# Two-layer hybrid decoder on eight cores: W_in loaded in 13 column blocks, five of its eight row chunks early, and two buffers for three attention tiles

## The chip, the cores and the metric

The kernel runs on the 8 cores of one Trainium2 chip. Each core takes 2 of the 16 sequences and runs the same program on its own rows; the cores exchange nothing. The time is the device time in microseconds (us) of the slowest core. Engine names are those of the profile: PE is TensorE, DVE is VectorE, ACT is ScalarE, POOL is GpSimd, SP is SyncE. Loads and stores of activations go through SP's DMA queue. Weights go through POOL's, since they are cast from float32 to bfloat16 on the way.

## What is computed

Two layers, each on rows of 1024 values:

```python
h = rms_norm(x, g_pre)
q_h, f_h, i_h, z_h, q_a, k_a, v_a, z_a = split(h @ w_in)   # 6400 columns
o_h = rms_norm(hgrn2(q_h, f_h, i_h, lb), g_head) * silu(z_h)   # 8 heads, state 128x128
o_a = sliding_window_attention(rotary(q_a), rotary(k_a), v_a, sinks) * silu(z_a)
y = concat([o_h, o_a]) @ w_out
x = x + rms_norm(y, g_post)
```

The columns of `w_in` are, in order, q_h, f_h, i_h and z_h (1024 each), q_a (1024), k_a and v_a (128 each) and z_a (1024). `hgrn2` is a gated linear recurrence over chunks of 64 rows with a running state. The attention looks back over 128 rows, with 16 query heads on 2 key heads.

## The kernel before

A core holds 32 tiles of 128 rows: 16 for its first sequence (tiles 0 to 15) and 16 for its second (16 to 31). A layer has two phases.

Phase A goes over the 32 tiles. `tile_load` brings x and the rotary table through SP. `tile_chains` normalises, transposes to xT and forms the 13 column blocks of `h @ W_in` (`proj`, lines 499 to 505: 8 matmuls of 128x512, one for each chunk c of 128 rows of W_in, into one of three banks pj in turn). Each block goes through ACT, DVE and POOL to the gates (gate_h, gate_a), to kt, qt, Vb, qa and kdup. Between the forget logits and the rest stands a chain: ACT writes tE and tL, POOL multiplies tE by LB, ACT takes its logarithm, POOL subtracts to tF, and PE sums tF over rows with `tri` into bank pb. `tile_core` runs the recurrence (banks pc0, pc1; A_bf holds the masked scores) and then the attention, for two key heads g and two halves pr, so four groups: scores of the previous 128 rows into bank pb, exponential to PTp (ACT), scores of the current rows into the same bank pb, exponential to PTc, 8 products with V into pms, then den, rden and 4 products into O_bf on DVE. Last, O_bf is transposed to OT and stored. The tiles are emitted as load of ti+2, chains of ti+1, core of ti.

Phase B goes over the 32 tiles again, with W_out (16 chunks of 128 rows, 1024 columns): 32 matmuls a tile, a norm, and POOL's addition of x.

The weights share one buffer. W_in is chunks 0 to 7 of 6400 columns each; W_out overlies the first 16384 of these columns, so it touches chunks 0 to 2 and leaves chunks 3 to 7 free. Before, all of the buffer has one key `'W'`, and one group of 32 DMAs of 128x1600 (lines 432 to 437) loads W_in on one semaphore: the first matmul of a layer waits for all 32, and in layer 1 the group waits until the last matmul of phase B has read W_out.

At the start of a layer SP waits for everything before it (`drain`, line 408), then loads the parameters and the first two x tiles. DVE forms LB with two reciprocals of 128x1024.

What an engine does next is decided at build time. `_schedule` (lines 146 to 222) plays all operations through a rough cost model and lets each engine take, of its first ten ready operations, the one that could start first. A group of DMAs counts there as

```python
return 0.06 * len(recs), 2.5 + tot / 150e3
```

that is 0.06 us of the issuing engine for each DMA. `flush` then writes one fixed instruction list for each engine, with semaphore waits (line 255) ahead of the operation that needs them. So a waiting instruction holds everything behind it on its engine. All instructions are emitted from line 268; rows of the profile are told apart by their tiles.

Of the kernel before, what the change touches and what calls it, by code (L numbers as in the profile page):

```python
# [9 lines left out]
F32 = mybir.dt.float32  # L10
BF16 = mybir.dt.bfloat16
# [265 lines left out]
def build_program(n_layers=2, n_seq=2, n_tiles=16, dbg=None):  # L277
# [27 lines left out]
    with ExitStack() as es:  # L305
        P = Prog(nc, es)
# [12 lines left out]
        tF2 = sb("tF2", [128, 512], F32)  # L319
# [17 lines left out]
        A_bf = sb("A_bf", [128, 4, 128], BF16)  # L337
        o_sb = sb("o_sb", [128, 512], F32)
# [3 lines left out]
        PTp = sb("PTp", [128, 4, 128], BF16)  # L342
        PTc = sb("PTc", [128, 4, 128], BF16)
        oa_tmp = sb("oa_tmp", [128, 4, 64], F32)
# [58 lines left out]
        pjrot = [0]  # L403

        for l in range(n_layers):
# [26 lines left out]
            fns = []  # L432
            for c in range(8):
                for j in range(4):
                    fns.append(lambda e, c=c, j=j: e.dma_start(out=Win[:, c, j * 1600:(j + 1) * 1600],
                                                              in_=w_in[l, c * 128:(c + 1) * 128, j * 1600:(j + 1) * 1600]))
            P.dma_group('pool', ag_w, fns, writes=['W'])
# [12 lines left out]
            def tile_chains(ti):  # L450
                if True:
# [127 lines left out]
            def tile_core(ti):  # L579
                if True:  # L580
# [47 lines left out]
                    for hg in range(2):  # L628
                        gs = slice(hg * 512, (hg + 1) * 512)
                        for hh in range(4):  # L630
# [3 lines left out]
                        P.emit('dve', lambda e: e.tensor_tensor(out=A_bf[:], in0=pc[0][:].rearrange("p (a t) -> p a t", a=4),  # L634
                                                                in1=tribf[:].unsqueeze(1).broadcast_to([128, 4, 128]), op=ALU.mult),
                               reads=['pc0', 'tribf'], writes=['A_bf'], banks=['pc0'])
                        for hh in range(4):
                            hd = hg * 4 + hh
                            P.emit('pe', lambda e, hh=hh, hd=hd: e.matmul(pc[1][:, hh * 128:(hh + 1) * 128], lhsT=A_bf[:, hh, :], rhs=Vb[:, hd * 128:(hd + 1) * 128],
                                                                         start=(hh == 0), stop=False, skip_group_check=True),  # L640
                                   reads=['A_bf', K_Vb], writes=['pc1'], banks=['pc1'])
# [5 lines left out]
                        for ch in range(2):  # L647
                            rows = slice(ch * 64, (ch + 1) * 64)
                            for hh in range(4):
# [3 lines left out]
                                       reads=[K_kt, K_Vb, 'A_bf'], writes=['pc0'], banks=['pc0'])  # L653
# [30 lines left out]
                    for g in range(2):  # L684
                        for pr in range(2):
                            prow = slice(pr * 64, (pr + 1) * 64)
                            rq = qaT[prow, 4 * g:4 * g + 4, :]
                            blocks = ([(KTp, kktp, mprev, 'mprev', 0, PTp, 'PTp', VAp, kvap)] if T > 0 else []) + [(KT, kkt, mcur, 'mcur', 1, PTc, 'PTc', VA, kva)]
# [54 lines left out]
            P.dma_group('pool', ag_w, fns, writes=['W'])  # L743
# [8 lines left out]
            def b_compute(ti):  # L752
# [9 lines left out]
                for h in range(2):  # L762
                    PB, kpb = banks2[h]
                    for c in range(16):
                        P.emit('pe', lambda e, c=c, h=h, OL=OL, PB=PB: e.matmul(PB[:], lhsT=OL[:, c, :], rhs=Wout[:, c, h * 512:(h + 1) * 512], start=(c == 0), stop=(c == 15)),
                               reads=kols + ['W'], writes=[kpb], banks=[kpb])
# [85 lines left out]
```

How the kernel before makes its waits and increments, by code:

```python
                def body(eng):  # L262
                    for it in queues[e]:
                        if it[0] == 'w':
                            eng.wait_ge(self.sem[it[1]], it[2])
                        else:
                            name, a, k = it[1]
                            getattr(eng, name)(*a, **k).then_inc(self.sem[it[2]], it[3])
```

## Time and profile before

| what | us |
|---|---|
| median of 2 timed runs (3960.49 to 3961.58) | 3961.04 |
| the profiled execution, its own time | 3955.6 |
| its span, from first to last instruction, slowest core | 3953.5 |
| PE busy | 3161.6 (80%) |
| DVE busy | 2067.7 (52%) |
| ACT busy | 2097.4 (53%) |
| POOL busy | 1113.3 (28%) |

In the page's 40 slices the DMA engines are nearly idle except in slice 0, in slices 17 to 20 and in the last four. PE's busy share is 7 or 8 tenths in phase A (slices 1 to 16 and 21 to 35), 9 tenths or more in phase B, and 0 in the first slice. The chain that ended last is 65% PE, 11% DVE, 9% issue, 6% ACT, 3% POOL and 3% DMA. The spans of the eight cores are 3942.6 to 3953.5 us at a mean granted clock of 0.88.

### The profile page before, as it was taken

The page shows a single profiled execution, that of the slowest core. Times are in us where ns is not written, and L with a number is a line of the kernel's source. Part 1 is how long each engine was busy: PE and PEld are TensorE (multiplying, and loading weights), DVE is VectorE, ACT ScalarE, POOL GpSimd, SP SyncE. Part 2 cuts the span into 40 slices and gives each one's busy share as a digit, 9 for nine tenths or more (in the row PEclk, how much of TensorE's full clock was granted, in tenths as well). Part 3 has the DMA queues.
Part 4 walks back from the last instruction along what each step waited for, and adds up shares of the span by engine and source line. Part 5 has one row for each costly group of instructions (what it writes and reads, how often), then busy time and mean ns, then how long its engine had stood idle before and what let it go on. Part 6 is the DMA issues. An engine that isn't in the chain of part 4 may idle for free.

```text
span 3953.5 us, 67058 instructions; the slowest of 8 cores (3942.6 to 3953.5 us)
## 1 busy us (share of the span) xinstructions
PE 3161.6 (80%) x19232; PEld 1609.0 (41%) x19232; DVE 2067.7 (52%) x5325; ACT 2097.4 (53%) x4857; POOL 1113.3 (28%) x1135
## 2 busy tenths in 40 slices
PE   0788888888788888869908888888888888888798
PEld 0344444444444444434404444444444444444343
DVE  2456555555566666632224565655555666666222
ACT  0555666565566666632205566566656666666222
POOL 1322222222222222213313222222232222223133
PEclk9988888888889889969959888888889998998699
DMA  9000000000000000057690000000000000001576
GB/s 162 20 16 19 23 23 23 23 23 23 23 23 23 23 23 23 17 118 225 217 166 18 23 23 15 20 23 23 23 23 23 23 23 23 23 23 26 136 226 194
DMA packets 72072, 212.48 MB, mean 54 GB/s; under 512 B 17056, under 2 KB 17696, under 8 KB 71712
## 3 DMA queue, kind: packets, MB, share of 16 engines
q1 hardware_dynamic: 57888, 173.59, 14.1%
q0 software_dynamic: 13824, 34.61, 5.7%
q8 instruction: 163, 2.67, 0.3%
q14 instruction: 197, 1.61, 0.1%
HBM read 175.66 MB, written 67.11 MB: 61 GB/s over the span
## 4 chain that ended last, share of the span: by engine, by line
PE 65%; DVE 11%; issue 9%; ACT 6%; POOL 3%; DMA 3%; another core or an unknown queue 1%; DVEq 0%; SPq 0%; ACTq 0%; POOLq 0%
PE pj L268 38%; PE pb L268 9%; PE pc L268 9%; PE pms L268 5%; PE ptr L268 3%; DVE O_bf L268 3%; DVE tR L268 2%; POOL tF L268 2%; DMA cs<-c_cs 2%; DVE tS L268 2%; DVE S_bf L268 1%; ACT PTc L268 1%; ACT PTp L268 1%; ACT tE L268 1%
## 5 line engine op out<-in xcount | busy, mean ns | idle before, releaser
L268 PE MATMUL pj<-Wbuf,xT 128*128 128x512 bf16 x6656 | 1556.4, 383 | 141.6 <-DMA Wbuf<-w_in 56.0
L268 PEld LDWEIGHTS pj<-Wbuf,xT 128*128 128x128 bf16 x6656 | 640.7, 101 | 833.6 <-issue 264.2
L268 POOL TENSOR_TENSOR tE<-tE,LB 128x512 f32<-128x512 f32 x128 | 162.3, 1268 | 1319.9 <-PE ptr L268 575.9
L268 ACT ACTIVATE junk<-pc 128x128 bf16<-128x128 f32 (+1 forms) x576 | 180.3, 313 | 297.6 <-PE pc L268 183.3
L268 PE MATMUL pb<-qaT,kT 64*128 64x512 bf16 x496 | 228.4, 461 | 135.1 <-ACT PTp L268 59.6
L268 ACT ACTIVATE tZ<-tZ 128x512 f32<-128x512 f32 x512 | 320.2, 625 | 16.8 <-ACT tZ L268 0.8
L268 DVE TENSOR_TENSOR tZ<-pj,tZ 128x512 f32<-128x512 f32 x128 | 88.1, 689 | 446.6 <-ACT tZ L268 303.7
L268 DVE SCALAR_TENSOR_TENSOR O_bf<-pms,rden,gate_a 128x64 bf16<-128x64 f32 x1024 | 286.3, 280 | 62.3 <-DVE O_bf L268 2.2
L268 DVE TENSOR_TENSOR tR<-pj,cs 128x256 f32<-128x256 f32 (+1 forms) x768 | 265.8, 349 | 95.0 <-PE ptr L268 64.9
L268 POOL TENSOR_TENSOR qa<-tR 128x256 bf16<-128x256 f32 x256 | 205.8, 804 | 344.3 <-DVE tR L268 343.2
L268 ACT ACTIVATE PTc<-pb 128x512 bf16<-128x512 f32 x256 | 152.9, 597 | 189.4 <-PE pb L268 127.4
L268 ACT ACTIVATE OT<-ptr 128x1024 bf16<-128x1024 bf16 x128 | 130.4, 1019 | 217.0 <-PE ptr L268 214.7
L268 POOL TENSOR_TENSOR gate_h<-tZ,ghead_b 128x512 bf16<-128x512 f32 x128 | 163.0, 1274 | 263.1 <-DVE tZ L268 262.9
L268 PE MATMUL pms<-Vaug,PTp 128*128 128x65 bf16 x960 | 142.3, 224 | 102.4 <-DVE O_bf L268 102.3
L268 POOL TENSOR_TENSOR tF<-tE,tL 128x512 f32<-128x512 f32 x128 | 162.4, 1268 | 207.2 <-ACT tE L268 132.6
L268 ACT ACTIVATE tZ<-pj 128x512 f32<-128x512 f32 x256 | 152.7, 596 | 111.0 <-PE pms L268 47.4
L268 DVE TENSOR_TENSOR tS<-pc,S 128x512 f32<-128x512 f32 x256 | 175.6, 686 | 63.2 <-PE pc L268 59.8
L268 ACT ACTIVATE PTp<-pb 128x512 bf16<-128x512 f32 x240 | 142.5, 594 | 112.2 <-PE pms L268 70.7
L268 DVE SCALAR_TENSOR_TENSOR tL<-pj,tL 128x512 f32<-128x512 f32 x128 | 88.1, 688 | 202.6 <-PE pms L268 149.2
L268 PE MATMUL pj<-ident,xn 128*128 128x128 bf16 x512 | 74.9, 303 | 149.1 <-DVE xn L268 145.4
L268 DVE SCALAR_TENSOR_TENSOR O_bf<-pc,rstdh,gate_h 128x128 bf16<-128x128 f32 x512 | 177.5, 347 | 22.2 <-ACT rstdh L268 1.5
L268 DVE TENSOR_TENSOR S<-tS,a_sb 128x512 f32<-128x512 f32 x256 | 182.3, 712 | 1.5 <-DVE O_bf L268 0.3
(107 smaller groups left out, 5449.4 us busy)
## 6 DMA issues: line engine op xcount, KB each, us to landing
xt<-x SPq DMA_DIRECT2D x108, 512.0 KB, 4.4
otd<-OT SPq DMA_DIRECT2D x64, 512.0 KB, 3.7
Wbuf<-w_in POOLq DMA_DIRECT2D x64, 400.0 KB, 51.3
O_bf<-otd SPq DMA_DIRECT2D x22, 512.0 KB, 5.6
OT<-otd SPq DMA_DIRECT2D x22, 512.0 KB, 5.6
tR<-x SPq DMA_DIRECT2D x20, 512.0 KB, 4.5
trb<-otd SPq DMA_DIRECT2D x20, 512.0 KB, 5.6
Wbuf<-w_out POOLq DMA_DIRECT2D x32, 256.0 KB, 14.3
```

Of the source, the lines that this page charges most:

```text
L268: getattr(eng, name)(*a, **k).then_inc(self.sem[it[2]], it[3])
```

## The change

Four edits. (1) W_in is loaded in 13 blocks of 512 columns (one of 256), each split in a lower part (chunks 0 to 2, 3 DMAs) and an upper part (chunks 3 to 7, 5 DMAs), each part with a semaphore of its own: 39 DMAs "lo" and 65 "hi". A matmul waits only for the part of the block that it reads. In layer 0 the lo parts of all blocks are issued first, then all hi parts. (2) The hi parts of layer 1 are emitted at the start of layer 0's phase B, and W_out writes only the keys of the lo parts. (3) A_bf, PTp and PTc get two buffers each, used in turn. (4) Three tiles that nothing used go.

```diff
-        tF2 = sb("tF2", [128, 512], F32)
-        A_bf = sb("A_bf", [128, 4, 128], BF16)
-        o_sb = sb("o_sb", [128, 512], F32)
+        A_bf2 = [sb("A_bf%d" % i, [128, 4, 128], BF16) for i in range(2)]
-        PTp = sb("PTp", [128, 4, 128], BF16)
-        PTc = sb("PTc", [128, 4, 128], BF16)
-        oa_tmp = sb("oa_tmp", [128, 4, 64], F32)
+        PTp2 = [sb("PTp%d" % i, [128, 4, 128], BF16) for i in range(2)]
+        PTc2 = [sb("PTc%d" % i, [128, 4, 128], BF16) for i in range(2)]
...
+        WBLK = [(1024, 512), (2048, 512), (3072, 512), (0, 512), (1536, 512), (2560, 512), (3584, 512), (512, 512),
+                (4096, 512), (4608, 512), (5120, 256), (5376, 512), (5888, 512)]
+        def load_w_in(l_, part):
+            rng_c = range(0, 3) if part == 'lo' else range(3, 8)
+            for bi, (c0, n_) in enumerate(WBLK):
+                fns_ = [(lambda e, c=c, c0=c0, n_=n_: e.dma_start(out=Win[:, c, c0:c0 + n_], in_=w_in[l_, c * 128:(c + 1) * 128, c0:c0 + n_])) for c in rng_c]
+                P.dma_group('pool', (ag_wlo if part == 'lo' else ag_whi)[bi], fns_, writes=['W%s%d' % (part, bi)])
...
-            P.dma_group('pool', ag_w, fns, writes=['W'])
+            load_w_in(l, 'lo')
+            if l == 0:
+                load_w_in(l, 'hi')
...
-                                   reads=[K_xT + '_%d' % c, 'W'], writes=[PJB[i]], banks=[PJB[i]])
+                                   reads=[K_xT + '_%d' % c, ('Wlo%d' if c < 3 else 'Whi%d') % WKEY[c0]], writes=[PJB[i]], banks=[PJB[i]])
...
+                            gi = (g * 2 + pr) % 2
+                            blocks = ([(KTp, kktp, mprev, 'mprev', 0, PTp2[gi], 'PTp%d' % gi, VAp, kvap)] if T > 0 else []) + [(KT, kkt, mcur, 'mcur', 1, PTc2[gi], 'PTc%d' % gi, VA, kva)]
...
-            P.dma_group('pool', ag_w, fns, writes=['W'])
+            P.dma_group('pool', ag_w, fns, writes=ALL_WLO)
+            if l + 1 < n_layers:
+                load_w_in(l + 1, 'hi')
```

Since the order on each engine comes out of `_schedule`, the edits also move instructions. Three places.

Place 1 is PE where one tile hands over to the next, in the second sequence of a layer (here between tiles 25 and 26). `pms<-Vaug,PT` are products of the attention of the older tile, `pb<-` its scores, `pj<-ident,xn` the transposes of the newer tile and `pj<-Wbuf,xT` its projections. Before:

```order
L268 MATMUL pms<-Vaug,PTc 128x65
L268 MATMUL pj<-ident,xn 128x128 x5
L268 MATMUL pb<-qaT,kT_0 128x512
L268 MATMUL pb<-mcur,ident 128x512
L268 MATMUL pj<-Wbuf,xT 128x512 x6
L268 MATMUL pms<-Vaug,PTp 128x65
L268 MATMUL pj<-Wbuf,xT 128x512 x2
```

Now:

```order
L268 MATMUL pms<-Vaug,PTc 128x65
L268 MATMUL pj<-ident,xn 128x128 x5
L268 MATMUL pj<-Wbuf,xT 128x512 x7
L268 MATMUL ptr<-ident,O_bf 128x128 x8
L268 MATMUL pj<-Wbuf,xT 128x512 x10
```

The older tile's last scores and products stood among the newer tile's projections; now they all stand ahead of them. In the first sequence (tiles 4 to 17) the order at this point was and is the second one. Now tiles 4 to 17 and 21 to 31 have one and the same order on PE; before, tiles 21 to 31 had the other.

Place 2 is ACT at the same handover, in the first sequence (end of the core of tile 9). `PTp` and `PTc` are the exponentials of the attention groups, `junk,ssq` the squares of the recurrence's output, `junk,ss` those of the next x tile. Before:

```order
L268 ACTIVATE PTc<-pb 128x512
L268 ACTIVATE junk,ssq<-pc 128x128 x3
L268 ACTIVATE PTp<-pb 128x512
L268 ACTIVATE junk,ssq<-pc 128x128
L268 ACTIVATE rstdh<-ssq 128x4
L268 ACTIVATE junk,ss<-xt 128x512
L268 ACTIVATE rstdh<-rstdh 128x4
L268 ACTIVATE PTc<-pb 128x512
L268 ACTIVATE junk,ss<-xt 128x512
L268 ACTIVATE rstd<-rstd 128x1
L268 ACTIVATE PTp<-pb 128x512
```

Now:

```order
L268 ACTIVATE PTc<-pb 128x512
L268 ACTIVATE PTp<-pb 128x512
L268 ACTIVATE junk,ssq<-pc 128x128 x4
L268 ACTIVATE PTc<-pb 128x512
L268 ACTIVATE rstdh<-ssq 128x4
L268 ACTIVATE junk,ss<-xt 128x512
L268 ACTIVATE rstdh<-rstdh 128x4
L268 ACTIVATE junk,ss<-xt 128x512
L268 ACTIVATE PTp<-pb 128x512
L268 ACTIVATE rstd<-rstd 128x1 x2
```

The exponentials of the third group (the first PTp and the second PTc shown) moved ahead of three squares and of one. On DVE one of the four products into O_bf of the third group moved behind the norm `xn`.

Place 3 is POOL in the chains of tile 31 of layer 0. Before, nothing stands between the elementwise operations. Now:

```order
L268 COPY kdup<-kdup 128x2x64
L268 DMA Wbuf<-w_in 128x512 x10
L268 TENSOR_TENSOR tE<-tE,LB 128x512
L268 DMA Wbuf<-w_in 128x512 x5
L268 TENSOR_TENSOR tF<-tE,tL 128x512
L268 DMA Wbuf<-w_in 128x512 x5
L268 TENSOR_TENSOR tL<-tL,OML 128x512
L268 TENSOR_TENSOR gate_h<-tZ,ghead_b 128x512
L268 DMA Wbuf<-w_in 128x512 x5
L268 TENSOR_TENSOR tE<-tE,LB 128x512
L268 DMA Wbuf<-w_in 128x512 x5
L268 TENSOR_TENSOR tF<-tE,tL 128x512
```

The hi loads of layer 1 stand there, not in phase B: each group may go as soon as tile 31's projection has read its block. 35 more DMAs follow: a group of 5, one of 15 ahead of the second `gate_h`, 5 and 5 around the last `qa`, and 5 behind the 16 of W_out. SP's list is the same in both kernels.

## Rows read from the trace of the kernel before

**Rows 1.** Chain that ended last, core 1: start us, us, what.
```profile
23.63 42.19 DMA cs<-c_cs
...
256.35 5.20 PE pj L268 x24
...
974.16 5.20 PE pj L268 x24
...
1081.30 3.91 PE pj L268 x18
...
1669.35 3.91 PE pj L268 x18
...
1974.25 13.52 POOL Wbuf L268 x26
1993.62 9.33 DMA x<-S
2009.06 35.88 DMA cs<-c_cs
...
2070.09 8.01 PE pj L268 x24
```
**Rows 2.** Busy time by stretch: span, PE, PEld, DVE, ACT, POOL, granted clock, DMA share, GB/s.
```profile
256.35:974.16 717.81, 601.09 (x3782) 310.41 (x3780) 420.17 (x1121) 435.32 (x980) 197.32 (x213) 0.86 0.08 22
1081.30:1669.35 588.05, 497.51 (x3241) 260.43 (x3240) 358.95 (x961) 369.99 (x840) 171.30 (x181) 0.90 0.08 22
```
**Rows 3.** Timeline, first sequence, one handover (tile 9 to 10), ACT, DVE and PE.
```profile
483.69 0.59 ACT L268 ACTIVATE PTp<-pb 128x512 bf16<-128x512 f32 x1
486.13 0.62 ACT L268 ACTIVATE junk<-xt 128x512 bf16<-128x512 f32 x1
484.42 0.58 PE L268 MATMUL pb<-qaT,kT 64*128 64x512 bf16 x1 [1.02 <-ACT PTp L268]
487.90 1.44 DVE L268 SCALAR_TENSOR_TENSOR O_bf<-pms,rden,gate_a 128x64 bf16<-128x64 f32 x4
489.26 0.74 DVE L268 TENSOR_SCALAR xn<-xt,rstd 128x1024 bf16<-128x1024 f32 x1
490.12 0.60 ACT L268 ACTIVATE PTc<-pb 128x512 bf16<-128x512 f32 x1 [1.27 <-PE pms L268]
490.86 0.21 PE L268 MATMUL pms<-Vaug,PTc 128*128 128x65 bf16 x1 [0.23 <-ACT PTc L268]
```
**Rows 4.** Timeline, POOL's weight loads: start us, us, what (three of them).
```profile
1.63 17.05 POOL L268 DMA_DIRECT2D Wbuf<-w_in  x32
1683.21 8.53 POOL L268 DMA_DIRECT2D Wbuf<-w_out  x16 [1.05 <-PE pms L268]
1974.25 16.92 POOL L268 DMA_DIRECT2D Wbuf<-w_in  x32 [1.49 <-PE pc L268]
```
**Rows 5.** Timeline, chains of tile 10: POOL, and who waits for it.
```profile
498.52 1.26 POOL L268 TENSOR_TENSOR tE<-tE,LB 128x512 f32<-128x512 f32 x1 [21.15 <-PE ptr L268]
501.35 1.27 POOL L268 TENSOR_TENSOR tF<-tE,tL 128x512 f32<-128x512 f32 x1 [1.57 <-ACT tE L268]
518.16 1.27 POOL L268 TENSOR_TENSOR gate_h<-tZ,ghead_b 128x512 bf16<-128x512 f32 x1 [2.72 <-DVE tZ L268]
519.52 0.60 ACT L268 ACTIVATE tZ<-pj 128x512 f32<-128x512 f32 x1 [0.39 <-POOL gate_h L268]
```
**Rows 6.** Timeline, DVE and PE at the start.
```profile
87.38 1.05 DVE L268 TENSOR_SCALAR xT<-pj,gpre 128x128 bf16<-128x128 bf16 x3
102.70 8.68 PE L268 MATMUL pj<-Wbuf,xT 128*128 128x512 bf16 x32 [33.79 <-DMA Wbuf<-w_in]
```
**Rows 7.** Timeline between the layers.
```profile
1990.92 2.62 POOL L268 TENSOR_TENSOR S<-S,xt 128x1024 f32<-128x1024 f32 x1
2038.54 0.63 ACT L268 ACTIVATE junk<-xt 128x512 bf16<-128x512 f32 x1 [63.26 <-DMA cs<-c_cs]
2068.03 0.28 DVE L268 TENSOR_SCALAR xT<-pj,gpre 128x128 bf16<-128x128 bf16 x1
```

More of the change, by code:

```diff
@@ L403, in build_program @@
         pjrot = [0]
+        WBLK = [(1024, 512), (2048, 512), (3072, 512), (0, 512), (1536, 512), (2560, 512), (3584, 512), (512, 512),
+                (4096, 512), (4608, 512), (5120, 256), (5376, 512), (5888, 512)]
+        WKEY = {c0: bi for bi, (c0, n_) in enumerate(WBLK)}
+        ag_wlo = [P.dma_agent("wlo%d" % i) for i in range(len(WBLK))]
+        ag_whi = [P.dma_agent("whi%d" % i) for i in range(len(WBLK))]
+        ALL_WLO = ['Wlo%d' % i for i in range(len(WBLK))]
+        def load_w_in(l_, part):
[3 more added lines that the diff above has]
+                P.dma_group('pool', (ag_wlo if part == 'lo' else ag_whi)[bi], fns_, writes=['W%s%d' % (part, bi)])
         for l in range(n_layers):
@@ L430, in build_program @@
             P.emit('act', lambda e: e.activation(out=OML[:], in_=LB[:], func=AF.Ln, scale=-1.0, bias=1.0), reads=['LB'], writes=['OML'])
[L432 to L436, printed above, removed]
-            P.dma_group('pool', ag_w, fns, writes=['W'])
+            load_w_in(l, 'lo')
+            if l == 0:
+                load_w_in(l, 'hi')
             def tile_load(ti):
@@ L629, in tile_core @@
                         gs = slice(hg * 512, (hg + 1) * 512)
+                        A_bf = A_bf2[hg]
+                        K_A = 'A_bf%d' % hg
                         for hh in range(4):
@@ L635, in tile_core @@
                                                                 in1=tribf[:].unsqueeze(1).broadcast_to([128, 4, 128]), op=ALU.mult),
-                               reads=['pc0', 'tribf'], writes=['A_bf'], banks=['pc0'])
+                               reads=['pc0', 'tribf'], writes=[K_A], banks=['pc0'])
                         for hh in range(4):
@@ L640, in tile_core @@
                                                                          start=(hh == 0), stop=False, skip_group_check=True),
-                                   reads=['A_bf', K_Vb], writes=['pc1'], banks=['pc1'])
+                                   reads=[K_A, K_Vb], writes=['pc1'], banks=['pc1'])
                         for hh in range(4):
@@ L652, in tile_core @@
                                                                                         rhs=Vb[rows, hd * 128:(hd + 1) * 128], start=True, stop=True),
-                                       reads=[K_kt, K_Vb, 'A_bf'], writes=['pc0'], banks=['pc0'])
+                                       reads=[K_kt, K_Vb, K_A], writes=['pc0'], banks=['pc0'])
                             P.emit('dve', lambda e, gs=gs: e.tensor_tensor(out=tS[:], in0=pc[0][:], in1=S[:, gs], op=ALU.add), reads=['pc0', 'S'], writes=['tS'], banks=['pc0'])
@@ L765, in b_compute @@
                         P.emit('pe', lambda e, c=c, h=h, OL=OL, PB=PB: e.matmul(PB[:], lhsT=OL[:, c, :], rhs=Wout[:, c, h * 512:(h + 1) * 512], start=(c == 0), stop=(c == 15)),
-                               reads=kols + ['W'], writes=[kpb], banks=[kpb])
+                               reads=kols + ALL_WLO, writes=[kpb], banks=[kpb])
                     P.emit('act', lambda e, h=h, PB=PB, SS=SS: e.activation(out=junk[:], in_=PB[:], func=AF.Square, accum_out=SS[:, h:h + 1]),
```

1 line of the change is left out of this document (removed).

## The prediction

> **What bounds the kernel now.** I read the chain that ended last first, then busy time by stretch, then the timelines at the places that the chain names. The chain shows four kinds of time. Phase B (two stretches) is PE back to back and is not touched. Phase A is 32 tiles a layer, and the chain repeats once a tile. In the first sequence it repeats 14 times between 256.35 and 974.16: 717.81 / 14 = 51.27 us a tile. In the second it repeats 12 times between 1081.30 and 1669.35: 588.05 / 12 = 49.00 us a tile [rows 1, 2]. The two do the same work, but the engines' fixed lists differ between them. The stretches show it: the quicker form has a granted clock of 0.90 against 0.86 and loses less of PE's time. Layer 1 repeats both. The third kind is the start: PE's first projection is at 102.70, and it waited for W_in [rows 6]. The fourth is the gap between the layers, from the loads' issue at 1974.25 to 2070.09 [rows 1].
>
> **Part 1, the start.** Before, PE waits for all 32 loads. Now it needs lo and hi of the first block only: 39 + 5 of 104 DMAs, well under half of the bytes. What is late next is xT: DVE writes its last three chunks at 87.38 to 88.43, behind the reciprocals for LB, which wait for parameters loaded through SP [rows 6]. So PE can start at 88.5 at the earliest with x landing as it does: 102.70 - 88.5 = 14.2 us. From that I take something back. The last blocks land when the whole load ends, about 103 or later, since each row of a DMA is now 512 columns and no longer 1600; the later projections of tile 0 may wait for them. If nothing of the load got slower, the gain is 14; if the load ran 20 us longer, most of it would be gone. In the other direction x itself took 42.19 us to land beside the big packets [rows 1]; were that halved, 14 to 21 more us could go, but the blocks' arrival stands against it. I take -12, with bounds 0 and -28.
>
> A page of the Trainium skill bears on this ("DMA: Bandwidth & Descriptors", section on queues, rings and completion order): each DMA engine goes round the queues that have work, a packet at a time. By that rule smaller weight packets would leave x more turns. No run here shows it yet; with it the term would lie nearer -28 and the sum 16 lower.
>
> **Part 2, between the layers.** POOL issues 32 DMAs in 16.92 us at 1974.25, and only then adds S at 1990.92; the store of S takes 9.33 us beside the loads; then SP's drain opens, parameters and x are issued until 2009.8, and x lands at 2038.5 after some 30 us in competition with W_in [rows 1, 4, 7]. From there the norm, the reciprocals and xT take until 2068.3 (29.8 us), and PE starts at 2070.09. Note that the weights were hardly last there: without any wait for them the start would be only 1.8 us earlier. What can move is when x lands. Now 39 DMAs are issued, at 16.92 / 32 = 0.53 us each: 20.6 us, so S is added 3.7 us later and the store is done about 2007. The load is 9.8 MB in place of 26.2; at the same rate (26.2 MB in about 96 us) it ends 36 us after 1975, near 2011. So x (issued near 2010 to 2013) lands with the queues nearly free. An x tile and the parameters are 2.6 MB, 10 us at that rate: 2020. Add 29.8: 2050. That is -20. Bounds: 0 if the parameters' landing is slow for another reason, and -28 if x lands 2 us after issue.
>
> **Part 3, layer 1's hi loads in tile 31 of layer 0.** 65 DMAs, and POOL holds 0.53 us for each; W_out's 16 took 8.53 [rows 4]. The scheduler counted 0.06. They stand between POOL operations that others wait for. I lay tile 31 over tile 10 [rows 5]. Ten DMAs (5.3 us) start when the second block is read, about 497.9; tE goes at 503.3, where it was 498.52 (+4.8). Five more stand ahead of tF (+5.9), and PE's sum over tF waits for it. Five more ahead of tL, which frees a bank for the fourth projection (+8.4). Ten more until the second tF (+11.7). Then 5 and 15 more until the second gate_h: 536.5, where it was 518.16 (+18.3). ACT's next tZ waits for that gate_h (519.52, 0.39 us behind it) and holds the exponentials of core 30 behind it. So core 30 and what follows end about 18 us later. The W_out loads and the last 10 delay only kdup, by some 29 us, which tile 31's core reads late enough. Phase B begins some 18 us later as well, so W_out is there. Term: +18, bounds 0 (if POOL's issue overlaps with its work) and +35 (all 65 x 0.53 us exposed).
>
> Here a rule of the Trainium skill speaks against the trace. "DMA: Bandwidth & Descriptors", on the anatomy of one DMA, calls descriptor generation small and says that many can be emitted before it shows. By that rule the term would be near 0 and the sum 18 lower. Rows 4 show 0.53 us for each of 80 DMAs, with S added only behind the last, so I stay with the rows.
>
> **Part 4, the tile handover in phase A.** Two effects. (a) In the first sequence (14 tiles a layer) ACT's exponential of the third group, which stood behind three squares at 483.69 and kept PE waiting 1.02 us, moves ahead [rows 3]. DVE has its products right up to xn, so little is gained there: the squares of x end as before (486.13 + 0.62), one of DVE's four products right before xn (1.44 us for four, 0.36 each) moves behind xn, and xn goes at 488.9 to 489.0, where it was 489.26. The last PTc (490.12) moves to about 488.7, so the products that waited for it until 490.86 go at 490.2. The projections of the next tile follow about 0.6 us earlier. 28 tiles x -0.57 = -16. (b) In the second sequence the quicker order is gone: tiles 21 to 31 now have the order of the first sequence. 51.27 - 0.57 = 50.7 against 49.00 is +1.7, x 12 x 2 = +41. Together +25. Bounds by the nearest rows: were all tiles to run at 49.00, -64; were nothing gained, +54 (24 x 2.27). The two buffers of A_bf move nothing on DVE: 0.
>
> **The sum.** -12 - 20 + 18 + 25 = +11. From the span: 3953.5 + 11 = 3964.5; the profiled execution's own time is 2.1 above its span, and the median is 5.4 above that time, so 3972.0 for the median (3961.0 + 11).
>
> **Rivals.**
> - *The two-buffer order is as quick as the old second one* (49.0 everywhere). For it: fewer waits at the handover, and the granted clock could reach 0.90. Against: DVE's products stand right up to xn in the handover [rows 3], and they are the same work. -64 - 12 - 20 + 18 = -78: 3883. Chance 0.08.
> - *Slower: the handover loses.* PE now has the scores of the fourth group (pb) ahead of the third group's 8 products, and those scores wait for PTc behind all four squares. If that exponential ends later than about 485.9 on rows 3's clock, the products, den, and xn are late, and the price is a wait such as that of 1.02 us in each of 52 tiles. Tiles of 52.2: 28 x 0.93 + 24 x 3.2 = +103, and -12 - 20 + 18: +89, 4050. By my own placing it ends near 485, less than 1 us before that point. Chance 0.08.
> - *POOL's issue is hidden* in tile 31: term 0, sum -7: 3954. The idle of POOL in a tile speaks for it, the chain through tE, tF and gate_h against. Chance 0.14.
> - *The change doesn't do what it says*: the finer blocks and the early hi loads start no projection sooner, because xT and not W_in opens each layer and x lands no earlier. For it: only 1.8 us lie between xT and the start in layer 1. Against: x waits beside 26.2 MB now. +18 + 25 = +43: 4004. Chance 0.12.
> - My forecast: 0.58.
>
> **How the numbers follow.** About 2% (79 us) is what a measurement here tells from no change. The main case has a spread of some 30 us, from the tile's bounds above all (0.5 us a tile is 26 us). Range 3925 to 4022: it holds the main case, the hidden issue and the unhelpful load; most of both outer rivals is left out. Under 3882 needs all of the first rival: 0.05. Over 4040 needs most of the second: 0.06. Within 2%: 0.89.
>
> **What would show it.** Chain repeats of 50.7 us in both sequences (right), 49 or 52 (wrong). DMA rows on POOL in tile 31, with tE about 5 us and the second gate_h about 18 us behind their places. PE's first projection near 88 in layer 0; x landing near 2020 plus the shift so far, and PE some 30 us behind it. If POOL issues a 512-column DMA in much less than 0.5 us, part 3 falls; if the chain's start still waits for W_in, part 1 does.

## The result, and the profile after

The changed kernel takes 1.0075 times as long as the one before (95% interval 1.0061 to 1.0089), about 30 us more; a second comparison gave 1.0068 (1.0050 to 1.0086). 3961.0 x 1.0075 is 3990.7 us, where 3972.0 was forecast with a range of 3925 to 4022. In many executions the cores of one die, or of both, had a clearly lower granted clock than in the others and took longer; these are left out of every ratio, and where a profile fell into one, the cores of its other die are read.

The profile read here is that of the second comparison: 3984.4 us, span 3982.9 us on core 5. Its own figures for what the table of before has: PE busy 3278.1 us (before 3161.6), DVE 2064.2, ACT 2108.0, POOL 1182.1 (before 1113.3). So PE is busy 116 us longer with the same products, and the span grew by 29.4. The spans and clocks of the cores show where to look. One of them:

```profile
core 5: 3982.9 us, clock 0.844
```

The mean granted clock is 0.843 to 0.846 on the eight cores, where it was 0.88 on every core.

To see where the time went I cut both spans at marks that occur in each of them: the 32 instructions `xn<-xt,rstd` of a layer on DVE, the last projection of the layer, and the first and last product of phase B. (Counted this way, the handover that rows 3 and 5 call tile 9 to 10 is the one from tile 7 to 8: 832 projections, eight tiles, stand ahead of it. Nothing hangs on the number.)

| stretch | before | changed | difference | forecast |
|---|---|---|---|---|
| start to xn of tile 4 | 284.0 | 266.5 | -17.5 | -12 (start) |
| tiles 4 to 17, layer 0 | 666.4 | 666.5 | +0.1 | -16 for both layers (term 4a) |
| tiles 4 to 17, layer 1 | 665.7 | 665.6 | -0.1 | in the line above |
| tiles 17 to 21 and 21 to 31, layer 0 | 202.9, 490.7 | 204.8, 512.3 | +23.5 | +41 for both layers (term 4b) |
| the same, layer 1 | 199.0, 490.2 | 204.5, 512.2 | +27.5 | in the line above |
| tile 31 to phase B, layer 0 | 105.6 | 126.7 | +21.2 | +18 (tile 31) |
| phase B and the gap to layer 1's first xn | 296.4 | 272.2 | -24.2 | -20 (gap) |
| first xn of layer 1 to tile 4 | 208.5 | 208.5 | 0.0 | 0 |
| tile 31 of layer 1 to the end | | | -1.1 | 0 |

The sum is +29.4. Three terms came out within 6 us of the forecast. The fourth, the handover, was forecast at +25 and is +51. The table compares one core with one core. The stretches of phase A hardly differ between cores, but the start, the gap and phase B differ by 3 to 8 us. By the medians over all eight cores the terms are -19.9 for the start, +50.9 for the handover (tiles 17 to 31 of both layers), +21.6 for tile 31 and -23.5 for phase B and the gap: the same picture.

**Phase A**, which answers to [rows 2]. Busy time by stretch of the changed kernel, core 5, tiles 4 to 17 and 21 to 31 of layer 0 (span, PE, PEld, DVE, ACT, POOL, granted clock, DMA share, GB/s):

```profile
266.51:933.04 666.53, 569.92 (x3510) 297.22 (x3510) 388.51 (x1042) 405.90 (x911) 183.53 (x197) 0.84 0.07 22
1137.84:1650.14 512.30, 439.00 (x2700) 229.04 (x2700) 299.15 (x802) 312.13 (x701) 139.82 (x150) 0.83 0.07 22
```

The same view of before, cut at the same tiles:

```profile
284.02:950.41 666.39, 557.61 (x3511) 287.85 (x3511) 390.12 (x1041) 404.21 (x910) 183.36 (x197) 0.86 0.08 22
1153.32:1644.03 490.71, 415.50 (x2700) 217.24 (x2700) 299.11 (x801) 308.37 (x700) 142.83 (x150) 0.90 0.08 23
```

Subtract PE's busy time from the stretch. In the first sequence PE stood idle 108.8 us before and 96.6 now: 12.2 less in 13 tiles, 0.94 a tile, more than the 0.57 that was forecast. But it is busy 12.3 us longer, for the same products (3510), at a clock of 0.84 in place of 0.86, and the stretch is as long as before to 0.2 us. In the second sequence the idle time is 75.2 before and 73.3 now, and the busy time is 23.5 longer at 0.83 in place of 0.90: the whole loss of 21.6 is there.

What PE waited for in tiles 4 to 17. Before (us in total, times, longest):

```profile
PE pb L268 <- ACT PTp L268: 19.0, 26, 1.3
PE pc L268 <- DVE A_bf L268: 13.5, 13, 1.1
PE pb L268 <- ACT rstd L268: 11.6, 13, 0.9
```

Changed:

```profile
PE pj L268 <- DVE xn L268: 18.2, 13, 1.7
PE pc L268 <- DVE A_bf L268: 14.7, 13, 1.4
PE pb L268 <- ACT rstdh L268: 11.2, 13, 1.0
...
PE pb L268 <- ACT PTp L268: 7.4, 23, 0.7
```

The wait for PTp fell from 19.0 to 7.4 us, as the change of [rows 3] promised. A wait for xn of 1.4 us a tile is new (before, 1.8 us in all 13 tiles): PE is done with the older tile earlier and finds the newer one not ready, since DVE's products stand right up to xn.

The timeline of PE behind that handover shows the clock. Changed, core 5:

```profile
475.23 3.15 PE L268 MATMUL pj<-Wbuf,xT 128*128 128x512 bf16 x7 [0.54 <-DVE xT L268]
478.17 0.97 PE L268 MATMUL ptr<-ident,O_bf 128*128 128x128 bf16 x8
```

Before, first sequence, and then second sequence (the quick order):

```profile
492.48 2.96 PE L268 MATMUL pj<-Wbuf,xT 128*128 128x512 bf16 x7 [0.54 <-DVE xT L268]
495.27 0.61 PE L268 MATMUL ptr<-ident,O_bf 128*128 128x128 bf16 x8
...
1255.89 1.66 PE L268 MATMUL pj<-Wbuf,xT 128*128 128x512 bf16 x6
```

A projection takes 3.15 / 7 = 0.45 us in the changed kernel, 0.42 before, and 0.28 in the quick order. The eight transposes behind take 0.97 against 0.61. At 2.4 GHz a projection takes 0.22 us (7.07 us for 32 in phase B), at 1.2 GHz 0.45: behind the handover the changed kernel is at the lower level for all of the seven projections and most of the transposes, while the quick order is back at the upper level after about the first of its projections.

The clock shows the same by itself: once a tile it falls to the lower level, and the orders differ in how long it stays there. Three such stretches (the clock is the third number from the end), before in the first sequence, before in the second, and changed:

```profile
481.45:495.11 13.66, 9.53 (x49) 4.14 (x50) 10.04 (x37) 5.46 (x20) 0.00 (x0) 0.50 0.01 2
...
1249.45:1256.28 6.83, 4.91 (x26) 2.06 (x24) 4.65 (x21) 2.29 (x6) 0.00 (x0) 0.50 0.01 1
...
513.04:530.11 17.07, 13.03 (x73) 6.20 (x73) 13.13 (x45) 6.27 (x21) 0.00 (x0) 0.50 0.00 0
```

On average PE is at the lower level for 14.0 us a tile in the first sequence before, for 9.5 in the quick order and for 17.0 in the changed kernel, and is busy for 9.7, 6.8 and 13.0 us of that. An estimate from these numbers: at most half of that busy time is what the lower level costs, so from before to changed up to 1.6 us a tile in the first sequence and 3.1 in the second. The busy time rose by 0.94 and 2.35, so the clock alone is enough to explain it. At the handover of the rows above, the changed kernel's clock falls at 465.25 and is back at 478.91. Around the fall PE works on short products of the recurrence and the attention, with waits of 1.08, 0.43 and 1.01 us ahead of those at 463.68, 465.68 and 468.81.

**The start** answers to [rows 6] and the first part of [rows 1]. POOL, ACT, DVE and PE of the changed kernel:

```profile
1.63 55.85 POOL L268 DMA_DIRECT2D Wbuf<-w_in  x104
...
37.00 1.28 ACT L268 ACT_TABLE_LOAD   x1 [37.00 <-DMA cs<-c_cs]
...
61.77 1.05 DVE L268 TENSOR_SCALAR xT<-pj,gpre 128x128 bf16<-128x128 bf16 x3
...
45.27 2.72 PE L268 MATMUL pj<-Wbuf,xT 128*128 128x512 bf16 x6 [2.03 <-DVE xT L268]
61.52 0.59 PE L268 MATMUL pj<-Wbuf,xT 128*128 128x512 bf16 x1 [13.54 <-DMA Wbuf<-w_in]
65.22 6.48 PE L268 MATMUL pj<-Wbuf,xT 128*128 128x512 bf16 x20 [3.11 <-DMA Wbuf<-w_in]
76.97 3.57 PE L268 MATMUL pj<-Wbuf,xT 128*128 128x512 bf16 x8 [5.27 <-DMA Wbuf<-w_in]
```

ACT has x at 37.00. Before it had it at 58.50:

```profile
58.50 1.28 ACT L268 ACT_TABLE_LOAD   x1 [58.50 <-DMA cs<-c_cs]
```

Of these 21.5 us, 7.6 are already there when SP issues the first x (at 14.09, before at 21.71), as the constants ahead of it land sooner too; x itself lands some 14 us quicker. PE starts at 45.27, where it was 102.70, but of these 57.4 us only 17.5 are left at tile 4: PE waits 26.1 us in five pieces for later blocks of W_in, and the last of them ends at 93.73. The load as a whole ends no sooner: the DMA engines are busy to about 103 us, before to about 100.

**Tile 31** answers to [rows 4, 5]. POOL, then PE:

```profile
1658.52 5.37 POOL L268 DMA_DIRECT2D Wbuf<-w_in  x10 [20.14 <-PE pj L268]
1663.81 1.37 POOL L268 TENSOR_TENSOR tE<-tE,LB 128x512 f32<-128x512 f32 x1
1665.02 2.75 POOL L268 DMA_DIRECT2D Wbuf<-w_in  x5
1667.71 1.35 POOL L268 TENSOR_TENSOR tF<-tE,tL 128x512 f32<-128x512 f32 x1
1668.92 2.73 POOL L268 DMA_DIRECT2D Wbuf<-w_in  x5
1671.59 1.24 POOL L268 TENSOR_TENSOR tL<-tL,OML 128x512 f32<-128x512 f32 x1
...
1669.20 2.05 PE L268 MATMUL pb<-tF,tri 128*128 128x512 f32 x2 [6.08 <-POOL tF L268]
```

Laid over tile 30 of the same kernel, each counted from its xn, tE is 4.2 us late (forecast 4.8), tF 5.3 (5.9) and tL 7.8 (8.4). PE waits 6.08 us for tF. The second tF is 13.9 us late (11.7) and the second gate_h 23.5 (18.3).

**Between the layers** answers to the end of [rows 1] and to [rows 7]. POOL, SP, ACT, DVE:

```profile
2004.82 20.62 POOL L268 DMA_DIRECT2D Wbuf<-w_in  x39 [1.41 <-PE pc L268]
2025.12 2.68 POOL L268 TENSOR_TENSOR S<-S,xt 128x1024 f32<-128x1024 f32 x1
...
2038.57 0.44 SPq L268 DMA_DIRECT2D xt<-x  x1
...
2045.98 0.63 ACT L268 ACTIVATE junk<-xt 128x512 bf16<-128x512 f32 x1 [40.13 <-DMA cs<-c_cs]
...
2055.54 6.55 DVE L268 RECIPROCAL S<-S 128x1024 f32<-128x1024 f32 x1
2062.01 6.50 DVE L268 RECIPROCAL yt<-yt 128x1024 f32<-128x1024 f32 x1
```

From the end of phase B to x on ACT it takes 41.8 us, where it took 64.9. PE's first projection is at 2053.05, 48.8 us behind the end of phase B and not 96.5. But its last chunks of xT stand behind the two reciprocals and come at 2068 to 2071, so at tile 4 of layer 1 only the gain at xn, 27.6 us, is left.

### The profile page after: what moved, and what is told of

It reads as the page before. It is cut to its first block, busy times and chain, and to the rows that moved or that the text cites. A ratio compares the mean times of both kernels' runs of the same rounds, so it can differ in the third digit from the quotient of the medians.

```text
span 4106.9 us, 67370 instructions; the slowest of 8 cores (4015.0 to 4106.9 us)
## 1 busy us (share of the span) xinstructions
PE 3409.7 (83%) x19232; PEld 1708.5 (42%) x19232; DVE 2064.9 (50%) x5325; ACT 2114.0 (51%) x4857; POOL 1181.3 (29%) x1279
## 4 chain that ended last, share of the span: by engine, by line
PE 67%; DVE 13%; issue 9%; ACT 4%; POOL 4%; DMA 2%; DVEq 1%; SPq 0%; ACTq 0%; another core or an unknown queue 0%; POOLq 0%
PE pj L268 41%; PE pc L268 10%; PE pb L268 7%; DVE O_bf L268 5%; PE pms L268 4%; PE ptr L268 4%; POOL tF L268 2%; POOL Wbuf L268 2%; DVE tR L268 2%; DVE tS L268 1%; DMA Wbuf<-w_in 1%; DVE xn L268 1%; ACT PTp L268 1%; DVE rden L268 1%; ACT Vb L268 1%
## 5 line engine op out<-in xcount | busy, mean ns | idle before, releaser
L268 PE MATMUL pj<-Wbuf,xT 128*128 128x512 bf16 x6656 | 1664.5, 404 | 133.3 <-DVE xT L268 45.8
L268 PEld LDWEIGHTS pj<-Wbuf,xT 128*128 128x128 bf16 x6656 | 671.9, 106 | 897.3 <-issue 475.3
L268 PE MATMUL pb<-qaT,kT 64*128 64x512 bf16 x496 | 241.6, 487 | 120.1 <-ACT rstdh L268 49.7
L268 POOL TENSOR_TENSOR qa<-tR 128x256 bf16<-128x256 f32 x256 | 187.9, 734 | 383.7 <-DVE tR L268 382.2
L268 PE MATMUL pc<-Vb,kt 64*128 64x128 bf16 x1024 | 113.6, 239 | 94.5 <-DVE A_bf L268 58.6
L268 DVE TENSOR_TENSOR tQ<-pb,tQ 128x512 f32<-128x512 f32 x128 | 87.7, 685 | 203.1 <-ACT tQ L268 203.0
L268 ACT ACTIVATE tQ<-tQ 128x512 f32<-128x512 f32 x256 | 161.4, 631 | 50.1 <-DVE tQ L268 38.5
## 6 DMA issues: line engine op xcount, KB each, us to landing
xt<-x SPq DMA_DIRECT2D x108, 512.0 KB, 4.0
otd<-OT SPq DMA_DIRECT2D x64, 512.0 KB, 2.9
O_bf<-otd SPq DMA_DIRECT2D x22, 512.0 KB, 5.6
OT<-otd SPq DMA_DIRECT2D x22, 512.0 KB, 5.5
tR<-x SPq DMA_DIRECT2D x20, 512.0 KB, 4.2
trb<-otd SPq DMA_DIRECT2D x20, 512.0 KB, 5.5
```

What stands on the lines that cost most here:

```text
L268: getattr(eng, name)(*a, **k).then_inc(self.sem[it[2]], it[3])
```

## The experiments

The theory after the result: the weight edits gain about 20 us by themselves, and the two buffers of edit 3 cost 40 to 50, all through the order that the build-time scheduler gives PE, not through the buffers. The rivals: the buffers themselves are slow; or the early issue of the upper rows is the main cost; or the second sequence is quick for a reason of its own (its place, its data) and not for its order.

### Edit 3 alone

```diff
...
+        PTp2 = [sb("PTp%d" % i, [128, 4, 128], BF16) for i in range(2)]
+        PTc2 = [sb("PTc%d" % i, [128, 4, 128], BF16) for i in range(2)]
...
+                            gi = (g * 2 + pr) % 2
...
```

The kernel before, with A_bf, PTp and PTc doubled as in the change, and the old load of W_in.

> The kernel before with edit 3 alone (two buffers each for A_bf, PTp and PTc), so with the lists of the changed kernel in phase A and the loads of before. Theory (the loss of the change is the order of the second sequence): tiles 21 to 31 take 51.2 us and not 49.0, in both layers, with some loss in the tiles around; 24 x 2.2 = 53 less some 2 us in the first sequence: +50 us, 1.013. Rival (the loss comes from the weight loads): no change, 1.000. Second rival (the two buffers gain the 0.57 us a tile that was forecast): 28 x -0.57 + 24 x 1.7 = +25 us, 1.006.

There is no ratio. Cores 4 to 7 of the profile, at a clock of 0.85, have spans of 3993.2, 3982.5, 3988.9 and 3985.6 us, 33 to 46 us above the same cores before. Core 5 by stretch, tiles 4 to 17 and 21 to 31:

```profile
280.32:945.57 665.25, 570.41 (x3510) 297.96 (x3510) 389.13 (x1041) 405.78 (x911) 183.43 (x197) 0.83 0.07 22
1150.57:1662.53 511.96, 438.55 (x2700) 228.17 (x2700) 299.13 (x801) 312.19 (x701) 139.75 (x150) 0.83 0.07 22
```

Length, busy time and clock are those of the changed kernel. So the handover's loss is edit 3's alone. The forecast of +50 was right for the handover (by the medians of these cores tiles 17 to 31 lose 51.4 us over both layers) and too large for the whole, as the other stretches came out some 12 us shorter in small pieces. Both rivals, no change and +25, are out.

### Edits 1, 2 and 4 without edit 3

The changed kernel with A_bf, PTp and PTc single again, which gives back the order of before in phase A. It ran in two comparisons. Against the changed kernel:

```diff
...
-        PTp2 = [sb("PTp%d" % i, [128, 4, 128], BF16) for i in range(2)]
...
+        PTp = sb("PTp", [128, 4, 128], BF16)
...
```

> The changed kernel without edit 3: the 13 blocks and the early upper rows with single buffers, so the orders of before in the tiles. Theory: start -18 us (tile 4 begins that much earlier in the changed kernel), tile 31 of layer 0 about +20, gap between the layers about -23: together -20 to -28 us, 0.993 to 0.995. Rival (the loads are what made the changed kernel slower): 1.005 or more. If this ratio and that of the two-buffer run add up to that of the change (1.0075), the parts are independent.

> The weight edits (1, 2 and 4) without the two buffers, once more, for a ratio. Theory: the two-buffer order costs 51.2 - 49.0 = 2.2 us in about 24 tiles (44 to 50 us with the tiles 17 to 21) and the weight edits by themselves gain: changed is +29, so this kernel should stand at 29 - 49 = -20, and by the stretches seen on the undisturbed cores of its first run at -10; I expect -10 to -20 us, a ratio of 0.995 to 0.9975, tiles 21 to 31 at 490.8 us, tile 31 to the first product of phase B at 126 (before 105.6). Rival: the weight edits change nothing by themselves (ratio 1.000), and the two buffers cost only 29 us.

Neither comparison gave a ratio. In the first, cores 0 to 3 of the profile have spans of 3927.7 to 3942.2 us, and the one execution with a clock of 0.87 or more on every core took 3943.9 us, beside 3956.8 and 3957.4 for two of the kernel before. In the second the profiled execution is of that kind: 3941.5 us, beside 3955.5 to 3963.4 for the kernel before, and 3940.0 by its span, 13.5 below that of before. One execution in each comparison gives no interval, but both lie 12 us or more below all of those. By stretch against before: start -12.9, tiles 21 to 31 488.8 us (-1.9), tile 31 to phase B +22.0, the gap -21.9. So the rivals, that these edits gain nothing or are what costs, fall. The first forecast (-20 to -28) was too good and the second (-10 to -20) holds: tile 31 gives most of the start's and the gap's gain back. The changed kernel's span minus this one is 42.9 us: the price of edit 3 (forecast 44 to 50). The parts nearly add up: -13.5 here and +39 for edit 3 alone (by medians) against +29.4.

### One order for both sequences

`_schedule` adds a margin to each dependency. Giving the operations of two tiles another margin tips it from one steady order into the other. No operation and no buffer differs from the kernel before.

```diff
-                    dn = done[i] + self.MARGIN
+                    dn = done[i] + op.m
...
+                P.margin_now = 0.25 if (ti_ == 1 or ti_ == 17) else P.MARGIN
```

With 1 and 17 both sequences settle into the quick order, with 2 and 17 both settle into the order of the first sequence.

> The kernel before, same instructions, same buffers, same loads; only the scheduler's margin is 0.25 in place of 0.3 for the operations emitted around tiles 1 and 17, after which both sequences settle into the order that the second one had (projections of the newer tile begun before the older tile's last attention products). Theory (the order alone makes 51.27 or 49.00 us): 28 tiles x -2.27 = -64 us, 0.984. Rival (the difference lies in the sequence or in the memory, not in the order): 1.000, and chain repeats of 51.3 in the first sequence.

> The kernel before, same instructions; the margin is 0.25 around tiles 2 and 17, after which both sequences have the order that the first one had. Theory: 24 tiles x +2.27 = +54 us, 1.014. Rival: 1.000. With the two-buffer run it also tells what the buffers themselves give: if they save nothing within an order, both runs come out alike.

Quick order everywhere: ratio 0.9854 (0.9796 to 0.9911). The three executions that it counts took 3914.5 to 3916.6 us. The ratio flatters it, and its interval is wide, since two of the four executions of before that it counts took 3981.3 and 3982.2 us with cores at a clock of 0.87. Against the other two (3956.8 and 3957.4) the gain is 42 us, 0.989, and by the spans (3915.0 and 3953.5) it is 38.5. The forecast was -64. Core 7, tiles 4 to 17:

```profile
289.14:927.35 638.21, 539.89 (x3510) 282.39 (x3510) 388.69 (x1041) 400.31 (x911) 187.58 (x197) 0.90 0.07 23
```

That is 49.1 us a tile in the first sequence, and this stretch gains 28.2 us in layer 0 and 29.3 in layer 1, as forecast. What the forecast left out is the way into the order: two tiles on the way take 52 to 56 us each in either sequence (tiles 17 to 21 are 2.5 and 8.6 us longer than before), and the start is 5 us longer.

The first sequence's order everywhere: no ratio; two executions took 4031.0 and 4033.2 us, the second with a span of 4031.7, 78 above that of before, where +54 was forecast. Core 7, tiles 4 to 17 and 21 to 31:

```profile
288.46:959.81 671.35, 561.62 (x3518) 288.97 (x3515) 391.90 (x1047) 404.47 (x911) 183.47 (x197) 0.86 0.07 22
1171.19:1683.73 512.54, 426.92 (x2701) 220.96 (x2700) 299.73 (x801) 310.85 (x700) 139.76 (x150) 0.87 0.07 22
```

Tiles 21 to 31 lose 21.8 and 23.1 us in the two layers, 45 of the 78. The rest is again the way into the order: tiles of 54 to 57 us ahead of each settled stretch, one of them inside the first row shown. Once settled, tiles take 51.2 us in both sequences.

The order and not the place decides: 51.3 us a tile in the second sequence with one order, 49.1 in the first with the other. The expectation had a test for the buffers as well: this run and the two-buffer run should come out alike if the buffers save nothing. In the settled stretch they do (512.5 and 512.0 us for tiles 21 to 31); in the total they don't (+71 and +39 by the medians of the cores), mostly for the way into the order. No run has the two-buffer order with single buffers, so that the buffers cost nothing themselves is inferred from this likeness. PE's time a tile, from these rows and those above (13 tiles in the first stretch, 10 in the second; for the first sequence's order, the first stretch of before and the second of this run):

| order | busy | idle | clock | a tile |
|---|---|---|---|---|
| first sequence's (first, second) | 42.9, 42.7 | 8.4, 8.6 | 0.86, 0.87 | 51.3, 51.3 |
| quick (first, second) | 41.5, 41.6 | 7.6, 7.5 | 0.90, 0.90 | 49.1, 49.1 |
| two buffers (both) | 43.8, 43.9 | 7.4, 7.3 | 0.84, 0.83 | 51.3, 51.2 |

The two-buffer order has the least idle time of the three and the longest busy time.

### The changed kernel again, and the upper rows issued later

The first is the changed kernel unaltered; its profile is the one read above. The second issues all 13 upper parts of layer 1 at the layer's start in the program's text. Being free to go as soon as W_out is issued, they come on POOL right behind it and behind tile 31's last operations.

```diff
-            if l == 0:
-                load_w_in(l, 'hi')
+            load_w_in(l, 'hi')
...
-            if l + 1 < n_layers:
-                load_w_in(l + 1, 'hi')
```

> The changed kernel once more, unaltered, beside the two variants of this job. Theory: 1.0075 as before, span near 3985 us, all tiles of both sequences 51.2 us.

> The changed kernel with one alteration: the upper rows of layer 1 are emitted at the start of layer 1 and no longer at the start of phase B. The scheduler's window of 1400 operations then lets POOL take them only behind tile 31's last elementwise operation and W_out's loads: the same early prefetch, some 20 POOL rows later. Theory (POOL's 0.53 us for each of 65 DMAs, inside tile 31's chain, costs what was predicted): tile 31 is 20 us shorter, nothing else moves: 20 us under the changed kernel, 1.0025 against before. Rival (tile 31's delay is taken up by slack in core 31 and in phase B's first loads): same as the changed kernel, 1.0075. Second rival (35 us of POOL's time ahead of phase B delays its first additions): over 1.0075.

Changed again: 1.0068 (1.0050 to 1.0086). Later: 1.0045 (1.0029 to 1.0061), span 3973.3, 9.6 below the changed kernel. Tile 31's projections take 37.5 us (changed 62.1, before 38.6), so the whole cost in tile 31 is gone, but the way from there to phase B takes 75.4 us (changed 64.6, before 67.0), and of the 20 us forecast only some 10 are gained: neither the theory nor a rival had this. POOL and PE, core 4:

```profile
1685.76 8.55 POOL L268 DMA_DIRECT2D Wbuf<-w_out  x16 [1.71 <-PE pms L268]
...
1695.78 16.98 POOL L268 DMA_DIRECT2D Wbuf<-w_in  x32 [0.23 <-issue]
1713.04 17.46 POOL L268 DMA_DIRECT2D Wbuf<-w_in  x33 [0.28 <-issue]
...
1760.88 8.41 PE L268 MATMUL pj<-Wbuf,O_bf 128*128 128x512 bf16 x32 [20.15 <-DMA O_bf<-otd]
```

PE waits 20.15 us for the first otd tile of phase B, where it waited 10.3 in the changed kernel: the DMA engines' share in 1685.50 to 1760.88 is 1.04 by the profile, that is, they are busy all the time, where it was 0.66 on the same way in the changed kernel.

### The upper rows spread over phase B

If that is a collision at phase B's door, five DMAs behind each of 13 tiles should avoid it.

```diff
-            if l + 1 < n_layers:
-                load_w_in(l + 1, 'hi')
...
+                if l + 1 < n_layers and 2 <= ti < 2 + len(WBLK):
+                    load_w_in(l + 1, 'hi', ti - 2, ['hook%d' % ti])
```

`hook` is written by POOL's addition of tile ti.

> The changed kernel, but each of the 13 upper parts of layer 1 is issued behind POOL's addition of one tile of phase B (tiles 2 to 14, 5 DMAs a tile). Theory A (the 8 us that the later issue of all 65 DMAs gave back were a collision of these loads with the first x and otd loads of phase B): tile 31's projections take 37 to 38 us as with the later issue, and the way to the first product of phase B 67 us and not 75; phase B keeps 224 to 227 us; the kernel is 18 to 22 us below the changed one, a ratio of 1.002 to 1.003 against before. Rival B: any load beside phase B costs the same 8 us there, only later: phase B takes 232 us, ratio 1.0045 as with the later issue. Rival C: 2.7 us of POOL in 13 tiles delays the additions of x and so the stores; phase B is over 235 us.

Ratio 1.0070 (1.0050 to 1.0089), span 3987.5: no better than the changed kernel. Theory A is right about the door: tile 31's projections take 37.5 us, and it is 66.6 to phase B. But phase B takes 247.7 us in place of 227.4 (by medians over the cores it is 25 us longer). DMA queues in phase B of this kernel (packets, MB, share of 16 engines), and loads (KB each, us from issue to landing):

```profile
q1 hardware_dynamic: 13163, 47.90, 59.6%
q0 software_dynamic: 9360, 8.20, 24.4%
...
O_bf<-otd SPq DMA_DIRECT2D x10, 512.0 KB, 8.1
```

The same load lands in 5.9 us in phase B of the changed kernel. PE waits for otd loads in ten places, 26.7 us in all, 11.4 of them at the door (changed: 11.6, 10.3 of them at the door). So inside phase B it waits 15.3 us in place of 1.3, and that is most of the 20. In the middle of phase B (1834.3 to 1920) the DMA share is 1.00; in the changed kernel (1850 to 1930) it is 0.74. So rival B had the kind of cost right and its size wrong (232 us), and rival C the size right (over 235 us) and the cause wrong: POOL's 2.7 us a tile are not what costs, since each of its additions still waits for DVE, 1.1 us or more. The loads themselves are dear beside the 48 MB that the phase moves.

### Short rows with one wait

To part the block size from the finer waits: the kernel before, with 104 DMAs of 128x512 in place of 32 of 128x1600, and still one semaphore.

```diff
-                for j in range(4):
...
+                for j in range(13):
...
```

> The kernel before with its W_in load cut into 104 DMAs of 128x512 (as in the change), but still one group that every matmul waits for. It tells the two parts of the start's gain apart. Theory (shorter rows let x through sooner, and only the finer waits turn that into time): x lands near 33 us in place of 58, the whole load ends at 103 to 125 us, and PE's first projection is no earlier than before: 0 to +40 us over both layers. Rival (the shorter rows themselves make the start quicker): first projection well before 100 us.

One execution of 3972.6 us, span 3971.0, 17 above the same comparison's median of before, inside the 0 to +40 forecast. POOL, ACT and PE at the start, then POOL in the gap, core 2:

```profile
1.63 55.87 POOL L268 DMA_DIRECT2D Wbuf<-w_in  x104
...
35.75 1.28 ACT L268 ACT_TABLE_LOAD   x1 [35.75 <-DMA cs<-c_cs]
...
104.61 5.57 PE L268 MATMUL pj<-Wbuf,xT 128*128 128x512 bf16 x13 [62.40 <-DMA Wbuf<-w_in]
...
1977.90 55.08 POOL L268 DMA_DIRECT2D Wbuf<-w_in  x104 [1.49 <-PE pc L268]
2032.14 3.21 POOL L268 TENSOR_TENSOR S<-S,xt 128x1024 f32<-128x1024 f32 x1
```

Short rows alone bring x from 58.50 to 35.75 and leave the whole load as long as it was (104.61 against 102.70). They gain nothing there, since PE waits for all of it. In the gap they cost: POOL issues for 55.08 us before it adds S, and the way from phase B to the first xn is 95.4 us in place of 72.4. In the changed kernel edit 2 leaves 39 DMAs there and POOL is held for 20.62 us; no run has edit 1 without edit 2, so what edit 1 alone would do in the gap is only bounded by this one.

### The quick order with fine loads

The block loads of edit 1, single buffers and the two margins of the quick order; first with the upper parts issued behind W_out, then with them spread over phase B. Both join edits shown above; this line is theirs in phase A:

```diff
+                P.margin_now = 0.25 if (ti_ == 1 or ti_ == 17) else P.MARGIN
```

> Blocks and early upper rows as in the run before, single buffers, and the quick order in both sequences (margin 0.25 around tiles 1 and 17). Theory (the three terms add): start -18, gap -23, order -46 as measured in the quick-order run: -87 us, about 3875 us, 0.978. Rival (the terms overlap, or the slower clock takes back what is saved): 0.985, no better than the order alone.

> Fine loads, upper parts spread over phase B as in the run before, single buffers, and the quick order in both sequences. Theory A: 8 to 10 us below the version with the upper parts issued together at the start of phase B (ratio 0.9826, median 3886.9): 3877 to 3879, ratio 0.980 to 0.981, tiles 4 to 17 at 638 and 21 to 31 at 490. Rival B or C: 3887 or more.

The first has a ratio of 0.9826 (0.9805 to 0.9847), 3883.9 to 3888.1 us, and is the quickest kernel of the study. It lies 26 to 33 us below the quick order alone, which ran in another comparison. The forecast of 0.978 was too good: it left out that the way to phase B is some 10 us longer with the upper parts behind W_out (76.1 us), as in the run above. The rival of 0.985 is just outside the interval. The second has 0.9857 (0.9838 to 0.9875), 3897.2 to 3908.8 us, where 3877 to 3879 was forecast: phase B takes 247.7 us here too (the first: 225.0), and the 10.6 us gained ahead of it (65.5 in place of 76.1) are not enough. In both, tiles 4 to 17 take 638 to 639 us.

## Why the prediction was right where it was, and wrong where it was not

*The total* lies in the range, within 2%, with the sign that the sum gave. The sum was 18 us too small against the span (+11, measured +29.4). That it is no further off is partly luck: the handover came out 26 us dearer than its term, and the start and the gap together 10 us better than theirs.

*Part 1, the start:* -12, measured -17.5. The step to x was too cautious: x landed 21.5 us sooner, and short rows alone do that (35.75 against 58.50 with one wait). The Trainium skill's rule that was weighed there ("DMA: Bandwidth & Descriptors", section on queues, rings and completion order: a packet from each queue in turn) agrees with these runs in its direction, and the size, 21.5 us for x, is near the upper end that was worked out there (14 to 21); but the term itself went to -17.5 and not to -28. The reason given for taking some back was right: the load ends no earlier, and 26.1 us of waits for later blocks stand against PE's early start. "PE's first projection near 88" was wrong (45.27), as DVE wrote the first chunks of xT ahead of the reciprocals. That PE's start 57.4 us sooner gave only 17.5 shows why the first product is a poor mark.

*Part 2, the gap:* -20, measured -24.2, in its own steps: 39 DMAs in 20.62 us (forecast 20.6), S added at their end, x with ACT 41.8 us behind the end of phase B (forecast about 46). The reciprocals were rightly kept in the sum, though not for PE's first projection: it came 7 us behind x and not some 30.

*Part 3, tile 31:* +18, measured +21.2. tE +4.2 (4.8), tF +5.3 (5.9), tL +7.8 (8.4). Further on the delays outgrew the forecast, with +23.5 (18.3) at the second gate_h. The Trainium skill's rule on descriptor generation ("DMA: Bandwidth & Descriptors", on the anatomy of one DMA), by which this term would be near 0, does not hold here: each DMA held POOL for 0.53 to 0.54 us, in blocks of 5, of 39 and of 104, and the rival of a hidden issue falls. That removing the cost gives 10 us and not 21 was not foreseen; the loads have to run somewhere, and later they collide with phase B's own.

*Part 4, the handover:* this is the step that failed, though the total held: +25, measured +51. (a) "28 tiles x -0.57 = -16" is 0. The waits went as said, and further: 0.94 us a tile. The step took PE's busy time as fixed; it rose by as much, with more of each tile at the lower clock. (b) "50.7 against 49.00" was 51.2 against 49.0 for the same reason; by the prediction's own signs that is neither the 50.7 that would confirm it nor the 52 that would refute it. The price in tiles 17 to 31 was +51 and not +41. "The granted clock could reach 0.90" was put down as a point for the first rival; it fell to 0.84 in the first sequence and from 0.90 to 0.83 in the second. That rival is out; the quick order does reach 49.1 everywhere, but not with two buffers.

*The other rivals:* the slower handover of 52.2 us a tile did not come. "The change doesn't do what it says" is refuted by x at 37.00 and the gap.

## What to carry to other kernels

Where orders of the same work get different granted clocks (0.83 to 0.90 here), a removed wait is not yet time: compare busy time at equal instruction counts, and the granted clock, before a stall is counted as a gain. In a kernel whose order a scheduler decides, an edit to buffers is first an edit to the order, and can be worth less than choosing the order itself (here some 40 us for one margin in two tiles, against 13.5 us for the weight edits). And a load moved out of a gap needs a place where neither its issuing engine nor the DMA engines are wanted; time the place it goes to, not only the one it leaves.

## What the runs showed of the hardware

- Three orders of the same products, with 7.3 to 8.6 us of PE's idle time a tile, run at granted clocks of 0.83 to 0.90, and PE's busy time goes from 41.5 to 43.9 us a tile. The clock falls once a tile and stays at the lower level for 9.5, 14.0 or 17.0 us on average. The order with the least idle time has the lowest clock. Its projections behind the handover take 0.45 us each where those of the quick order take 0.28; ahead of them PE waits 1.4 us for xn with nothing else to do, while the quick order has scores and projections of two tiles mixed there. That this mixing is the cause is argued from the rows; no run tried it by itself.
- A cast load of 128 rows holds POOL for 0.53 to 0.54 us, with 1600 columns (32 in 16.92 us) and with 512 (104 in 55.87, 39 in 20.62), and POOL's own operations wait behind it.
- A cast load in rows of 512 columns takes as long in all as one in rows of 1600 (104.61 and 102.70 us to the first product behind it), but a load on the other queue beside it lands 22.8 us sooner.
- 8.2 MB of cast loads spread through phase B took 24.4% of the DMA engines' time, and the phase's own 47.9 MB took 59.6%; phase B grew by 20 us on the cores read, by 25 in the median of all.
